# Narrower stationary tiles for three score levels, alternating halves in local attention, and earlier pooled mixing

### What does this kernel compute?

```python
def reference(...):
    h = einsum('bsd,de->bse', x, w_in) + b_in
    qa, fa, ia, ub, qc, kc, vc, z = _split_columns(h)
    o_a = hgrn2_mixer(qa, fa, ia, lower_bounds, a_norm_gain)   # 4 heads, 128 x 128 state
    o_b = pool_mixer(ub, pool_w, pool_scale)
    o_c = swa_sink_mixer(qc, kc, vc, attn_sinks)
    mix = concatenate([o_a, o_b, o_c]) * silu(z)
    y = einsum('bse,ed->bsd', mix, w_out) + b_out
    x = layer_norm(ALPHA * x + y, ln_gain, ln_bias)

# hgrn2_mixer, in each chunk: causal scores weighted by the decay between key s and query t
scores = einsum('bnthd,bnshd,bntshd->bnhts', qf, k, decay_ts)
o_intra = einsum('bnhts,bnshv->bnthv', scores, v)

# pool_mixer: per channel group, a linear map of the pooled values
mixed = einsum('bsgi,gio->bsgo', pooled, pool_w) * pool_scale

# swa_sink_mixer: own chunk of 64 and the one before, 2 key heads of 64 channels
s = einsum('bnqkgd,bnskd->bnkgqs', qh, kb) * 64 ** -0.5
o = einsum('bnkgqs,bnskd->bnqkgd', softmax_with_sink(s), vb)
```

### What was edited?

For the levels 16, 32 and 64 only the first 112, 96 and 64 keys of a chunk are loaded as stationary columns, and as many rows of the result are written; the masked copies of levels 8, 16 and 32 take 128, 112 and 96 partitions. In `logits` and `attend` the loops over the part `e` and the half `j` change places. On TensorE `pool_mix 0` moves from behind `chunk_scores 3 1` to behind `unit Q 2 1`, and `pool_mix 1` from behind `unit G 6 0` to behind `unit G 7 1`; ScalarE's list follows, and there `norm 2` goes ahead of `split_high 28`.

```diff
+KEY_ROWS = (P, 112, 96, 64)
...
 "pe":
-        unit Q 2 0; unit Q 2 1; chunk_out 0 1; chunk_scores 1 0; chunk_scores 1 1; unit G 7 0; unit G 7 1; unit Q 3 0;
-        unit Q 3 1; chunk_out 1 0; ...
-        unit G 3 0; unit G 3 1; chunk_scores 3 0; norm 2; chunk_scores 3 1; pool_mix 0; unit G 6 0; pool_mix 1;
-        chunk_out 3 0; unit G 6 1; chunk_out 3 1; unit O 0 0; ...
+        unit Q 2 0; unit Q 2 1; pool_mix 0; chunk_out 0 1; chunk_scores 1 0; chunk_scores 1 1; unit G 7 0; unit G 7 1;
+        pool_mix 1; unit Q 3 0; unit Q 3 1; chunk_out 1 0; ...
+        unit G 4 0; unit G 4 1; unit G 3 0; unit G 3 1; chunk_scores 3 0; norm 2; chunk_scores 3 1; unit G 6 0; chunk_out 3 0;
+        unit G 6 1; chunk_out 3 1; unit O 0 0; ...
 "act":
-        chunk_out 0 1; exponentials 2 0; sigmoid 3; exponentials 2 1; take G 7; split_high 22; take Q 3; sigmoid 4;
+        pool_mix 0; chunk_out 0 1; exponentials 2 0; sigmoid 3; exponentials 2 1; take G 7; pool_mix 1; split_high 22;
+        take Q 3; sigmoid 4; ...
-        sigmoid 7; sigmoid 8; split_high 27; norm 1; take G 4; split_high 28; norm 2; take G 3; pool_mix 0; mix 1;
-        sigmoid 9; sigmoid 10; chunk_out 3 0; pool_mix 1; take G 6; chunk_out 3 1; ...
+        take G 5; split_high 26; sigmoid 7; sigmoid 8; split_high 27; norm 1; take G 4; norm 2; split_high 28; take G 3;
+        mix 1; sigmoid 9; sigmoid 10; chunk_out 3 0; take G 6; chunk_out 3 1; ...
 def logits(p): ...
-                for j in range(KV):
-                    r = slice(j * HD, j * HD + HD)
-                    for e in range(2):
+                for e in range(2):
+                    for j in range(KV):
+                        r = slice(j * HD, j * HD + HD)
                         at = p * P + e * HD
                         mm = nc.tensor.matmul(logit(p, j, e), qt[r, 2 * at:2 * at + P], kt_[r, at:at + P], start=True, stop=True)
 def attend(p): ...
-                for j in range(KV):
-                    r = slice(j * HD, j * HD + HD)
-                    for e in range(2):
+                for e in range(2):
+                    for j in range(KV):
+                        r = slice(j * HD, j * HD + HD)
                         mm = nc.tensor.matmul(ov[r, :, e, :], v_win[:, e, p * P + j * HD:p * P + j * HD + HD],
                                               pv[:, j, e, :, :], start=True, stop=True)
 def chunk_scores(h, c): ...   # TensorE
-                    mm = nc.tensor.matmul(sc[:, P + 64 * n:P + 64 * n + 64], level[:, t], upper, start=True, stop=True)
+                    keys = slice(t.start, t.start + KEY_ROWS[n])
+                    mm = nc.tensor.matmul(sc[0:KEY_ROWS[n], P + 64 * n:P + 64 * n + 64], level[:, keys], upper, start=True, stop=True)
 def chunk_scores(h): ...      # VectorE
-                        dst = sct[c][:].rearrange("s (g two t) -> s g two t", two=2, t=lv)[:, :, 1, :]
-                        ins = nc.vector.copy_predicated(dst, masks[:, cols].rearrange("s (g t) -> s g t", t=lv),
-                                                        banks[2 + c][:, cols].rearrange("s (g t) -> s g t", t=lv))
+                        s = slice(0, KEY_ROWS[n])
+                        dst = sct[c][s, :].rearrange("s (g two t) -> s g two t", two=2, t=lv)[:, :, 1, :]
+                        ins = nc.vector.copy_predicated(dst, masks[s, cols].rearrange("s (g t) -> s g t", t=lv),
+                                                        banks[2 + c][s, cols].rearrange("s (g t) -> s g t", t=lv))
```

More of the change, by code:

```diff
@@ L208 @@
         chunk_scores 0 0; v_turn; p_turn 1; chunk_scores 0 1; attend 0; unit B 1 0; attend 1; unit B 1 1; chunk_out 0 0;
-        unit Q 2 0; unit Q 2 1; chunk_out 0 1; chunk_scores 1 0; chunk_scores 1 1; unit G 7 0; unit G 7 1; unit Q 3 0;
-        unit Q 3 1; chunk_out 1 0; unit G 2 0; unit G 2 1; chunk_out 1 1; chunk_scores 2 0; chunk_scores 2 1; norm 0;
-        unit G 1 0; unit G 1 1; norm 1; chunk_out 2 0; unit G 5 0; chunk_out 2 1; unit G 5 1; unit G 4 0; unit G 4 1;
-        unit G 3 0; unit G 3 1; chunk_scores 3 0; norm 2; chunk_scores 3 1; pool_mix 0; unit G 6 0; pool_mix 1;
@@ L213 @@
-        chunk_out 3 0; unit G 6 1; chunk_out 3 1; unit O 0 0; unit O 0 1; norm 3; unit O 1 0; unit O 1 1; unit O 2 0;
-        unit O 2 1; unit O 3 0; unit O 3 1; unit O 4 1; unit O 5 1; unit O 6 1; unit O 7 1""",
+        unit Q 2 0; unit Q 2 1; pool_mix 0; chunk_out 0 1; chunk_scores 1 0; chunk_scores 1 1; unit G 7 0; unit G 7 1;
+        pool_mix 1; unit Q 3 0; unit Q 3 1; chunk_out 1 0; unit G 2 0; unit G 2 1; chunk_out 1 1; chunk_scores 2 0;
+        chunk_scores 2 1; norm 0; unit G 1 0; unit G 1 1; norm 1; chunk_out 2 0; unit G 5 0; chunk_out 2 1; unit G 5 1;
@@ L215 @@
+        unit G 4 0; unit G 4 1; unit G 3 0; unit G 3 1; chunk_scores 3 0; norm 2; chunk_scores 3 1; unit G 6 0; chunk_out 3 0;
+        unit G 6 1; chunk_out 3 1; unit O 0 0; unit O 0 1; norm 3; unit O 1 0; unit O 1 1; unit O 2 0; unit O 2 1; unit O 3 0;
+        unit O 3 1; unit O 4 1; unit O 5 1; unit O 6 1; unit O 7 1""",
     "act": """
         split_high 4; split_high 5; split_high 6; take_forget 0; take_forget 1; take_forget 2; forget 0; forget 1; log 0;
-        split_high 7; mean_weights; log 1; split_high 8; take_forget 3; forget 2; end_exp 0; split_high 9; forget 3; end_exp 1; log 2;
@@ L218 @@
-        log 3; split_high 10; turn 0; exponentials 0 0; end_exp 2; split_high 11; exponentials 0 1; turn 1; end_exp 3;
-        turn 2; split_high 12; take CQ 0; turn 3; take CQ 1; split_high 13; near_state; branch; split_high 14; take B 0;
-        exponentials 1 0; exponentials 1 1; split_high 15; take CK 0; split_high 16; take Q 0; logits 0; sigmoid 0;
+        split_high 7; mean_weights; log 1; split_high 8; take_forget 3; forget 2; end_exp 0; split_high 9; forget 3;
+        end_exp 1; log 2; log 3; split_high 10; turn 0; exponentials 0 0; end_exp 2; split_high 11; exponentials 0 1; turn 1;
@@ L221 @@
+        end_exp 3; turn 2; split_high 12; take CQ 0; turn 3; take CQ 1; split_high 13; near_state; branch; split_high 14;
+        take B 0; exponentials 1 0; exponentials 1 1; split_high 15; take CK 0; split_high 16; take Q 0; logits 0; sigmoid 0;
         take G 0; split_high 17; sigmoid 1; logits 1; split_high 18; p_turn 0; take CV 0; split_high 19; take Q 1; v_turn;
         sigmoid 2; p_turn 1; attend 0; attend 1; split_high 20; take B 1; chunk_out 0 0; mix 0; split_high 21; take Q 2;
-        chunk_out 0 1; exponentials 2 0; sigmoid 3; exponentials 2 1; take G 7; split_high 22; take Q 3; sigmoid 4;
@@ L224 @@
-        split_high 23; chunk_out 1 0; split_high 24; take G 2; chunk_out 1 1; sigmoid 5; exponentials 3 0; norm 0;
-        sigmoid 6; split_high 25; take G 1; exponentials 3 1; chunk_out 2 0; chunk_out 2 1; take G 5; split_high 26;
-        sigmoid 7; sigmoid 8; split_high 27; norm 1; take G 4; split_high 28; norm 2; take G 3; pool_mix 0; mix 1;
-        sigmoid 9; sigmoid 10; chunk_out 3 0; pool_mix 1; take G 6; chunk_out 3 1; mix 2; mix 3; mix 4; mix 5; sigmoid 11;
-        norm 3; split_high 29; split_high 30; mix 6; mix 7; split_high 31; split_high 32; split_high 33; spread 0; spread 1""",
+        pool_mix 0; chunk_out 0 1; exponentials 2 0; sigmoid 3; exponentials 2 1; take G 7; pool_mix 1; split_high 22;
@@ new lines @@
+        take Q 3; sigmoid 4; split_high 23; chunk_out 1 0; split_high 24; take G 2; chunk_out 1 1; sigmoid 5;
+        exponentials 3 0; norm 0; sigmoid 6; split_high 25; take G 1; exponentials 3 1; chunk_out 2 0; chunk_out 2 1;
+        take G 5; split_high 26; sigmoid 7; sigmoid 8; split_high 27; norm 1; take G 4; norm 2; split_high 28; take G 3;
+        mix 1; sigmoid 9; sigmoid 10; chunk_out 3 0; take G 6; chunk_out 3 1; mix 2; mix 3; mix 4; mix 5; sigmoid 11; norm 3;
+        split_high 29; split_high 30; mix 6; mix 7; split_high 31; split_high 32; split_high 33; spread 0; spread 1""",
```

### Where does the old version spend its time?

One profiled execution on the slowest core, in us unless ns is written; L12 is line 12 of the kernel. 1 busy time (PEld: TensorE's weight loads), 2 busy tenths in 40 slices (PEclk: granted clock), 3 DMA queues, 4 the chain that ended last, 5 costly groups with the idle time before them and its releaser, 6 DMA issues.

```text
span 156.1 us, 2686 instructions; the slowest of 8 cores (153.4 to 156.1 us)
## 1 busy us (share of the span) xinstructions
PE 143.9 (92%) x941; PEld 130.1 (83%) x941; DVE 123.5 (79%) x297; ACT 106.0 (68%) x250; POOL 0.7 (0%) x5
## 2 busy tenths in 40 slices
PE   6289999999999999999999999999999899999930
PEld 2079999877777999999999999999999798788920
DVE  1084685519999699698989699989998889999983
ACT  3085561999996885668988469789996989720110
POOL 1000000000000000000000000000000000000000
PEclk9959999999999999999999999999999999999995
DMA  4899899970643008864447240412472999700033
GB/s 61 212 341 309 238 342 265 190 259 22 187 103 122 0 0 195 260 229 139 134 105 201 104 132 2 139 38 97 134 275 96 285 327 229 276 4 0 0 136 134
DMA packets 8258, 24.67 MB, mean 158 GB/s; under 512 B 1328, under 2 KB 2096, under 8 KB 8240
## 3 DMA queue, kind: packets, MB, share of 16 engines
q1 hardware_dynamic: 8096, 24.22, 51.3%
q10 hardware_dynamic: 144, 0.23, 0.9%
HBM read 23.40 MB, written 1.05 MB: 157 GB/s over the span
## 4 chain that ended last, share of the span: by engine, by line
PE 85%; DMA 4%; ACT 4%; DVE 3%; issue 1%; DVEq 0%; ACTq 0%
PE bank L529 31%; PE bank L555 14%; PE bank L544 14%; PE bank L484 14%; DMA raw<-w 4%; PE bank L682 2%; ACT w_hi L792 2%; PE bank L678 1%; PE bank L708 1%; PE bank L602 1%; PE bank L707 1%; PE bank L589 1%; DVE w_lo L1023 1%; PE bank L625 1%; PE bank L647 1%
## 5 line engine op out<-in xcount | busy, mean ns | idle before, releaser
L529 PE MATMUL bank<-xt_hi,w_hi 128*128 128x256 f32 (+2 forms) x144 | 42.6, 296 | 0.0
L529 PE MATMUL bank<-xt_hi,w_lo 128*128 128x256 f32 (+2 forms) x144 | 41.2, 286 | 0.0
L529 PE MATMUL bank<-xt_lo,w_hi 128*128 128x256 f32 (+2 forms) x144 | 41.2, 286 | 0.0
L1023 DVE TENSOR_TENSOR w_lo<-raw,w_hi 128x1024 fp32r<-128x1024 f32 x28 | 33.9, 1220 | 8.7 <-ACT w_hi L792 8.2
L792 ACT ACTIVATE w_hi<-raw 128x1024 fp32r<-128x1024 f32 x28 | 29.4, 1053 | 14.1 <-PE bank L529 7.5
L529 PEld LDWEIGHTS bank<-xt_hi,w_hi 128*128 128x128 f32 x144 | 27.4, 190 | 0.5 <-issue 0.3
L529 PEld LDWEIGHTS bank<-xt_lo,w_hi 128*128 128x128 f32 x144 | 27.4, 191 | 0.1
L529 PEld LDWEIGHTS bank<-xt_hi,w_lo 128*128 128x128 f32 x144 | 27.4, 190 | 0.0
L484 PE MATMUL bank<-xt_hi,w_hi 128*128 128x448 f32 x32 | 9.4, 395 | 3.7 <-ACT xt_hi L797 3.7
L544 PE MATMUL bank<-w_hi,xt_hi 128*96 128x512 f32 (+1 forms) x32 | 12.6, 395 | 0.0
L544 PE MATMUL bank<-w_lo,xt_hi 128*96 128x512 f32 (+1 forms) x32 | 12.6, 392 | 0.0
(11 more groups left out here) (162 smaller groups left out, 309.3 us busy)
## 6 DMA issues: line engine op xcount, KB each, us to landing
raw<-w SPq DMA_DIRECT2D x32, 512.0 KB, 5.0
prep<-xr SPq DMA_DIRECT2D x2, 512.0 KB, 8.6
out<-prep SPq DMA_DIRECT2D x4, 256.0 KB, 2.1
landing<-xt SPq DMA_DIRECT2D x2, 448.0 KB, 10.3
raw<-w SPq DMA_DIRECT2D x3, 256.0 KB, 7.5
kc<-consts SPq DMA_DIRECT2D x1, 755.0 KB, 11.7
landing<-xt SPq DMA_DIRECT2D x3, 224.0 KB, 7.1
decay<-b_out SPq DMA_DIRECT2D x1, 512.0 KB, 7.9
```

The costliest lines, as they stand in the source:

```text
L529: mm = nc.tensor.matmul(o, wx[:, c], xx[:, kt, toks], start=(kt == 0 and step == 0), stop=(kt == KT - 1 and step == 2))
L1023: nc.vector.tensor_tensor(lo, raw[n % RAWS][:], hi.bitcast(F32), ALU.subtract).then_inc(sem["w_lo"], 1)
```

### How fast was the old version?

| what | value |
|---|---|
| median of 3 runs | 157.56 us (155.72 to 158.24) |
| the profiled execution, its own time | 157.88 us |
| its span in the trace, slowest core | 156.1 us |
| TensorE matmul busy | 143.9 us, 92% of the span, 941 instructions |
| TensorE weight load busy | 130.1 us, 83% |
| VectorE busy | 123.5 us, 79%, 297 instructions |
| ScalarE busy | 106.0 us, 68%, 250 instructions |
| TensorE's share of the chain that ended last | 85% |
| VectorE busy in 60 to 150 us | 80.84 of 90 us |
| VectorE busy in 127 to 150 us | 21.52 of 23 us |
| granted TensorE clock in 60 to 150 us | 1.00 |

### Did it help?

Slower: a run takes 0.96% more time than it did.

| | before | after |
|---|---|---|
| median of 14 runs | 158.62 us (155.72 to 159.64) | 158.79 us (157.39 to 160.23) |
| ratio after to before | | 1.0096, 95% interval 1.0053 to 1.0139 |
| span of the profiled execution, slowest core | 156.1 us | 155.6 us |
| first attention logit product to first output product, median of the 8 cores | 56.99 us | 57.32 us |

The forecast was 155.4 us. By the ratio the kernel became about 1% slower; the two medians, over all runs, lie only 0.1% apart. The ratio leaves out, for each kernel, the runs more than 1.5% above that kernel's own fastest; nine of the fourteen runs before lie above that line (fastest 155.72 us) and one of the fourteen with the change (fastest 157.39 us), so the ratio can overstate the loss. The size of the loss is therefore taken from the traces.

What follows compares the result with a forecast made beforehand. TensorE was taken to bound the kernel where the change acts, until VectorE binds. Gains of 1.3, 0.65 and 0.55 us sum to 2.5 us, with 0.4 us given back: 157.56 - 2.1 = 155.4 us, range 153.7 to 157.3 us.

Steps and rivals of the forecast that it cites:

- Score levels: Score products of levels 16, 32, 64: shorter weight loads save 0.16 us a chunk, 1.3 us for eight chunks.
- Attention: Logit and attend products: alternating halves overlap fully, eight records take 0.44 instead of 0.60 us; four groups give 0.65 us.
- Pooled mixing: Moved pooled products: the first one's 0.73 us wait at bank 6 goes, less 0.15 us for VectorE's last scores; 0.55 us.
- The give-back to VectorE: Output stage: some 0.4 us of the gain returns as waits on VectorE, busy 21.5 of its 23 us.

Runs made afterwards that it cites:

- the second: The change, unaltered, measured again against the kernel before: ratio 1.0082 (1.0033 to 1.013), first logit product to first output product again 57.32 us.

### Why was the prediction wrong?

The forecast was 155.4 us, 1.4% faster than 157.56 us, with a range of 153.7 to 157.3 us; the measured median was 158.79 us, and the kernel came out 1% slower by the ratio. (Over its fourteen runs the kernel before came to 158.62 us, so 1.06 us of the distance is not the change's.) The main cause of the measured outcome is the product of level 64 with 64 stationary columns. Before its weight load TensorE's loads pause for 0.067 us, and again before the next wide one. With 96 columns there instead of 64 and nothing else changed, the two score chunks of a head took 1.67 us instead of 2.11, and the stretch from the first attention logit product to the first output product, which holds all changed steps, fell from 57.32 to 56.28 us (before the change: 56.99). With the narrower levels alone, the rest of the kernel as before, that stretch was 57.40 us, so this part carries the whole loss of 0.33 us.

- **Score levels, forecast -1.3 us, measured +0.41 us.** The forecast took 0.16 us off each of eight chunks, since shorter loads would let the products follow each other sooner. The step that failed was to take the load's length as the only thing that changes with its columns. The lengths were right: 176, 165 and 134 ns for 112, 96 and 64 columns, 191 ns for 128. What was missed is the pause in front of a load of 64 columns and in front of the wide load behind it; they left 0.03 us of gain on the narrowed products and put 0.14 us on the wide products that follow. With 112, 96 and 96 columns and nothing else changed the gain was 0.12 us a chunk in heads 1 and 2, three quarters of the forecast, and 0.63 us for the stretch; 0.26 us more went into a longer wait at bank 6 (0.73 to 0.99 us).
- That this comes of going between 64 and more columns, and not of a change of width as such, is borne out by head 0: the level 64 of its second chunk stands directly before attention's products, whose loads have 64 columns too. With the levels alone narrowed, level products and attend products together went there from 0.61 + 0.60 = 1.21 us to 0.58 + 0.49 = 1.07 us, a gain, while a chunk that is followed by wide loads lost about 0.1 us. In the kernel with the whole change the two even interleave. The first attend product (L649) starts between the two records of level 64 (L685, the last of the first row and the third row; start, length, engine, line):

```profile
82.12 0.53 PE L685 MATMUL bank<-prep 128*96 128x64 f32 x3
82.39 0.32 PE L649 MATMUL bank<-pt,v_win 128*64 128x128 f32 x1
82.49 0.22 PE L685 MATMUL bank<-prep 128*64 128x64 f32 x1
```

The Trainium skill, TensorEngine Tiling (Array Packing), Tiling Modes, says that "Changing tiling mode (not just tile) drains the TensorE", and its section When to Use Tiling names column tiling for 64 stationary columns or fewer. The traces agree: no pause at 112 and 96 columns, two of 0.067 us around 64. The mode itself is not in the records, and no width between 64 and 96 was tried, so that the pause is a drain is argued and not shown.
- The kernel before held the hint: its unit of twelve products behind attention took 1.68 us in the chain, 0.19 us more than twelve times the 0.124 us from one start to the next inside it, and its first load came after 0.171 us of idle time. In front of the first attend load, too, the loads had paused, for 0.067 us. I read the products' lengths and not what stood around them.
- **Attention, forecast -0.65 us, measured -0.10 us.** The forecast was that products on the two halves of 64 partitions would overlap fully if they alternated. The step that failed was to read 0.60 us for eight records as a partial overlap of the two halves. In the records of the kernel before an attend step's products already start in pairs, 0.013 to 0.015 us apart, with about 0.11 us from pair to pair: four times 0.11 is 0.44 us. The other 0.16 us is the way from wide loads into those of 64 columns, which no order of the halves removes: where level 64 with its 64 columns stands ahead, the same eight records took 0.49 us in the old order, and behind a wide unit 0.59 us in the new one. Alternating gained 0.10 us in the two logit steps (1.19 to 1.09 us), where before two of the sixteen records started alone, one pair's worth of time, and nothing in a separate attend step (0.60 to 0.59 us).
- **Pooled mixing, forecast -0.55 us, measured 0.00 us.** The forecast was that the 0.73 us for which the first pooled product waited at bank 6 would go, less 0.15 us for VectorE's last scores. With the pooled products moved and the attention order changed, but all levels at 128 columns, the stretch was 56.89 us, 0.10 us under before, and those 0.10 us are attention's. The wait of 0.73 us did vanish, but not its time. The step that failed was to look for VectorE's limit only at the scores. Its work from there on, with a 1.22 us weight split in it, now holds TensorE: 0.40 us at the last chunk's product, for the state update that stands behind the split. Without that wait TensorE would ask for the low part of the second mixed tile at about 126.13 - 0.40 = 125.73 us, and VectorE ends it at 125.46 + 0.42 = 125.88 us. With the state update placed ahead of the split TensorE's wait only moved from the last chunk's product to the first output product (0.42 us), and the stretch stayed (57.36 us).
- **The give-back to VectorE, forecast 0.4 us in the output stage.** It is real but stands ahead of the output stage, at the last chunk's product, and with the waits around it took the whole gain of the pooled part. The output products took 22.40 us before and after.

The sum of the parts, -0.10 + 0.41 + 0.00 = +0.31 us, matches the change's own +0.33 us. The ratio says about 1.5 us. Over all runs the slowest core's medians are 0.17 us apart in the first measurement and 0.7 us in the second, where the middle core of the eight lost 0.43 us. So a loss of 0.3 to 0.4 us is shown; what the ratio says beyond it was not settled.

### What carries over to other kernels?

Before making a stationary tile narrower, look at the width of the loads on both sides of it: in this kernel 96 columns were free of pauses and gained 0.24 us for two chunks, 64 columns between wider loads cost 0.20 us. A short product belongs beside others of its own shape, or its pause must be priced from the row behind it. When a wait is to be removed from one engine, add up the other engine's list to the next meeting point and not only to the first one; otherwise the wait comes back a step later.

### What did the runs show of the hardware that was not expected?

- A float32 load of 64 columns, shorter than one of 128 by 57 ns (134 against 191 ns), cost more than it gave wherever wider loads stood on both sides of it: two pauses of 0.067 us in the loads of such a chunk.
- The attend products, which write two halves of 64 partitions, already started in pairs 0.013 to 0.015 us apart when the program wrote all of one half ahead of the other, and 0.006 to 0.008 us apart when it alternated them; which two products form a pair is not in the records. The Trainium skill, TensorEngine Tiling (Array Packing), Tiling Modes, states that tiles operate independently, which such starts fit.
